# Stick-breaking heads computed in pairs on array halves, with panels and dilated projections dealt anew between the steps

## What was changed

The four heads become two pairs `p`, each of two heads `z`. The two heads of a pair issue their scores alternately, on rows 0 to 63 and 64 to 127 of the array, and their values alternately, on columns 0 to 63 and 64 to 127. Each head of a pair has three banks: the first those it had, the second the two banks that turn blocks elsewhere and the bank of the outputs. The dilated units 5 to 7 get one filling panel instead of two; three panels move to the stick-breaking stage. Four of the eight dilated projections are made between the steps of the pairs, the other four in the first four turns of the projection loop. Eight sigmoids move ahead of the stage. VectorE gates the dilated projections in place and GpSimd adds them from there. The same sums are made.

```diff
-        o += [(f"in_{l}", i) for i in (*range(18), 22, 23, 18, 24, 19, 25, 20, 26, 21, *range(27, 40))]
+        o += [(f"in_{l}", i) for i in (*range(18), 22, 23, 18, 24, 19, 25, 20, 26, 21, *range(27, 37))]
+        o += [(f"proj_dil_{l}", 0)] + [(f"in_{l}", i) for i in range(37, 40)]
+        o += [(f"proj_dil_{l}", m) for m in range(1, 4)]
         for m in range(DC):
-            o += [(f"proj_dil_{l}", m), (f"proj_sb_{l}", m)]
+            o += [(f"proj_dil_{l}", m + 4)] if m < 4 else []
+            o += [(f"proj_sb_{l}", m)]
...
+        def stick_bank(l, p, z, b):
+
+            if b == 2 and z:
+                return bank_o[:, 0:256]
+            return t_banks.of(("stick", l, p, b))[:, :] if z else bank_s[:, b, :]
+
+        def stick_block(l, p, z, kb, first, width):
+
+            b, c0 = place[kb]
+            return stick_bank(l, p, z, b)[:, c0 + first:c0 + first + width]
...
+        def unit_fillers(u):
+            return (2 * u, 2 * u + 1) if u < 5 else (u + 5,)
...
+            def stick_scores(p):
...
+                for kb in (0, 1, 3, 2):
+                    for z in range(2):
+                        rows, w = slice(64 * z, 64 * z + 64), T - kb * P
+                        if p and z == 1 and kb == 2:
+                            pe.wait_ge(*split_lo.upto(("o_stick", l, p - 1)))
+                        m = pe.matmul(stick_block(l, p, z, kb, 0, w), qk[rows, 14 + p, kb * P:(kb + 1) * P],
+                                      qk[rows, 12 + p, kb * P:T], start=kb < 3, stop=False,
+                                      skip_group_check=True)
...
+            def stick_values(p):
+
+                pe.wait_ge(*func.upto(("weights", l, p, 1)))
                 for kb in range(TB):
                     w = T - kb * P
+                    for z in range(2):
+                        head = 768 + (2 * p + z) * HEAD
+                        m = pe.matmul(bank_o[64 * z:64 * z + 64, kb * P:T], v2_tok[:, kb, head:head + HEAD],
+                                      spent[:, z, flat[kb]:flat[kb] + w], start=kb == 0, stop=kb == TB - 1,
+                                      skip_group_check=True)
...
-            for h in range(4):
-                stick_scores(h)
-                x_product(pe, filler(l, 16 + h), taken, filler(l, 16 + h))
-                if h:
-                    stick_values(h - 1)
-                else:
-                    turn_heads(0)
-                    turn_heads(1)
-                stick_weights(h)
-            stick_values(3)
+            fill(13)
+            turn_heads(0)
+            turn_heads(1)
+            fill(14)
+            stick_scores(0)
+            fill(15)
+            fill(16)
+            proj(0, 0)
+            stick_weights(0, 0)
+            stick_weights(0, 1)
+            fill(17)
+            stick_values(0)
+            stick_scores(1)
+            fill(18)
+            fill(19)
+            proj(0, 1)
+            stick_weights(1, 0)
+            stick_weights(1, 1)
+            proj(0, 2)
+            proj(0, 3)
+            stick_values(1)
             for m in range(DC):
+                if m < 4:
+                    proj(0, m + 4)
+                proj(1, m)
...
+            def gate_dilated(m):
+
+                key = (f"proj_dil_{l}", m)
                 rest_ahead(dve, key)
+                dve.wait_ge(*func.upto(("sigmoid", l, m)))
+                dve.wait_ge(*used.upto(panel_of[key]))
+                dve.tensor_tensor(gates[:, m, :], l_banks.of(key)[:, :], gates[:, m, :], ALU.mult).then_inc(
+                    *taken.done(key))
...
-                pool.tensor_tensor(part[:, m % 2, 0, :], part[:, m % 2, 0, :], part[:, m % 2, 1, :], ALU.add).then_inc(
+                y = part[:, m % 2, m // 2 % 2, :]
+                pool.tensor_tensor(y, y, gates[:, m, :], ALU.add).then_inc(
                     *paired.done(("y2", l, m)))
```

More of the change, by code:

```diff
@@ L1843, in mixer_2_pe @@
                 dilated_scores(u)
-                for n in (2 * u, 2 * u + 1):
+                for n in unit_fillers(u):
                     x_product(pe, filler(l, n), taken, filler(l, n))
@@ L1859, in turn_heads, with stick_weights @@
                 m.then_inc(*turned.done(("heads", l, pair)))
-            def stick_scores(h):
-                po, ch = 64 * (h % 2), h // 2
-                if h == 0:
+            def stick_scores(p):
+                if p == 0:
                     pe.wait_ge(*taken.upto(("o", l, n_units - 1)))
                 else:
[L1866 to L1875, removed]
+                    pe.wait_ge(*func.upto(("weights", l, p - 1, 1)))
+                for b in range(2):
+                    claim(pe, t_banks, ("stick", l, p, b), func, ("weights", l, p, 1))
+                for kb in (0, 1, 3, 2):
[6 more added lines that the diff above has]
+                                      skip_group_check=True)
+                m.then_inc(*scored.done((l, "stick", p)))
+            def stick_weights(p, z):
                 pe.wait_ge(loaded["masks"], 16)
@@ L1879, in stick_weights @@
                 pe.wait_ge(loaded["minus"], 16)
-                pe.wait_ge(*shaped.upto(("strict", l, h)))
+                pe.wait_ge(*shaped.upto(("strict", l, p, z)))
                 for kb in range(TB):
-                    bk, c0 = place[kb]
                     w = T - kb * P
-                    pe.matmul(bank_s[:, bk, c0:c0 + P], ident_bf[:, :], masks_f[:, :],
+                    pe.matmul(stick_block(l, p, z, kb, 0, P), ident_bf[:, :], masks_f[:, :],
                               start=False, stop=False, skip_group_check=True)
-                    m = pe.matmul(bank_s[:, bk, c0:c0 + w], suffix[:, :], spent[:, z, flat[kb]:flat[kb] + w],
+                    m = pe.matmul(stick_block(l, p, z, kb, 0, w), suffix[:, :], spent[:, z, flat[kb]:flat[kb] + w],
@@ L1887, in stick_weights @@
                                   start=False, stop=kb == TB - 1, skip_group_check=True)
                     for k2 in range(kb + 1, TB):
-                        w2, c2 = T - k2 * P, c0 + (k2 - kb) * P
-                        pe.matmul(bank_s[:, bk, c2:c2 + w2], minus[:, :], spent[:, z, flat[k2]:flat[k2] + w2],
+                        w2 = T - k2 * P
+                        pe.matmul(stick_block(l, p, z, kb, (k2 - kb) * P, w2), minus[:, :],
+                                  spent[:, z, flat[k2]:flat[k2] + w2],
@@ L1891, in stick_weights @@
                                   start=False, stop=False, skip_group_check=True)
[L1892 to L1896, removed]
-                if h:
-                    pe.wait_ge(*split_lo.upto(("o_stick", l, h - 1)))
+                m.then_inc(*mixed.done(("weights", l, p, z)))
+            def stick_values(p):
+                pe.wait_ge(*func.upto(("weights", l, p, 1)))
@@ L1915, in mixer_2_pe @@
-            stick_values(3)
-            for m in range(DC):
[L1917 to L1922, removed]
+                    for z in range(2):
[3 more added lines that the diff above has]
+                                      skip_group_check=True)
@@ new lines, in stick_values, with fill, proj @@
+                m.then_inc(*mixed.done(("o_stick", l, p)))
+            def fill(n):
+                x_product(pe, filler(l, n), taken, filler(l, n))
+            def proj(f, m):
+                key = (f"proj_{('dil', 'sb')[f]}_{l}", m)
+                bank = claim(pe, l_banks, key, taken, key)
+                product(pe, key, [bank[:, :]], lambda c: [o_hi2[:, 2 * f + c, :]], lambda c: [o_lo2[:, 2 * f + c, :]],
+                        None if m else lambda c: pe.wait_ge(*split_lo.upto(("o_stick" if f else "o", l, c))))
@@ L1967, in round_heads @@
                         t_banks.of(("heads", l, pair))[:, :], TB)[1], ACT.Copy).then_inc(*split_hi.done(("o", l, pair)))
[L1969 to L1984, removed]
-                act.activation(spent[:, z, :], spent[:, z, :], ACT.Ln, bias=1.0).then_inc(
[L1986 to L1995, removed]
@@ L1996, in mixer_2_act, with round_stick, sigmoid, round_fill @@
-            round_stick(3)
+            def round_stick(p):
+                act.wait_ge(*mixed.upto(("o_stick", l, p)))
+                round_value(act, ("o_stick", l, p), o_hi2[:, 2 + p, :], bank_o[:, :])
+            def sigmoid(i):
+                act.wait_ge(*taken.upto((inp, 24 + i)))
+                act.activation(gates[:, i, :], gates[:, i, :], ACT.Sigmoid).then_inc(*func.done(("sigmoid", l, i)))
+            def round_fill(n):
+                round_ahead(act, filler(l, n))
+            def round_proj(f, m):
+                round_ahead(act, (f"proj_{('dil', 'sb')[f]}_{l}", m))
@@ new lines, in magnitudes @@
+            def magnitudes(p):
+                act.wait_ge(*scored.upto((l, "stick", p)))
+                if p:
+                    act.wait_ge(*mixed.upto(("o_stick", l, p - 1)))
+                for z in range(2):
+                    for b, n in enumerate(sizes):
```

(111 more changed lines are left out.)

## The program it belongs to

```python
def stick_breaking_attention(q, k, v):      # swept over 128-query blocks
    def block(args):
        q_blk, b = args
        z = jnp.einsum('bhqd,bhkd->bhqk', q_blk, k).astype(jnp.float32) * (dh ** -0.5)
        qpos = b * Q_BLOCK + jnp.arange(Q_BLOCK)
        past = kpos[None, :] < qpos[:, None]
        log_beta = jax.nn.log_sigmoid(z)
        log_keep = jnp.where(past, jax.nn.log_sigmoid(-z), 0.0)
        after = lax.cumsum(log_keep, axis=3, reverse=True) - log_keep
        w = jnp.where(past, jnp.exp(log_beta + after), 0.0)
        return jnp.einsum('bhqk,bhkd->bhqd', w, vf)
...
def hybrid_mixer(h, w_in, w_proj_dil, w_proj_sb, w_out, cos, sin):
    proj = h @ w_in
...
    gate_dil = jax.nn.sigmoid(proj[..., o2:o3])
    gate_sb = jax.nn.sigmoid(proj[..., o3:])
    y = gate_dil * (o_dil @ w_proj_dil) + gate_sb * (o_sb @ w_proj_sb)
    return y @ w_out
```

## Where the time went without the edit

| | |
|---|---|
| time, median of 3 runs | 2730.58 us (2729.06 to 2734.09) |
| the profiled execution | 2732.37 us, span 2730.5 us |
| TensorE matmul busy | 2600.8 us (95%) |
| VectorE busy | 1320.3 us (48%) |
| ScalarE busy | 969.5 us (36%) |
| GpSimd busy | 200.1 us (7%) |
| first layer, first stick-breaking scores to the output panels | 1075.2 to 1178.9 us |
| the first filling panel behind those scores, 24 products | 1077.5 to 1083.2 us |
| mean granted TensorE clock | 0.977 |
| TensorE's share of the chain that ended last | 89% |

### One profiled run, no edit

How to read it: one execution, slowest core, us unless ns; L and a number is a source line. 1 busy time by engine, 2 the same in 40 slices (tenths; PEclk the granted TensorE clock), 3 DMA queues, 4 the chain that set the end, 5 groups by cost and what they waited for, 6 DMA issues and landing times.

```text
span 2730.5 us, 31052 instructions
## 1 busy us (share of the span) xinstructions
PE 2600.8 (95%) x12563; PEld 2084.2 (76%) x12563; DVE 1320.3 (48%) x1725; ACT 969.5 (36%) x1290; POOL 200.1 (7%) x155
## 2 busy tenths in 40 slices
PE   6997994999999999999999999999999998999998
PEld 6876772788888877678888888888887766888886
DVE  5356995534345343374343454444543426543444
ACT  5354883322233223543222342222412245422222
POOL 0001113300003200010000000000050001000000
PEclk9998996999999999999999999999999999999999
DMA  3117983222224321032222232232332202222222
GB/s 135 62 55 248 408 346 124 93 93 98 95 84 132 98 78 43 14 115 94 98 93 93 87 107 93 93 101 88 122 103 85 64 15 84 94 94 93 100 91 72
DMA packets 88724, 292.35 MB, mean 107 GB/s; under 512 B 11506, under 2 KB 16514, under 8 KB 88322
## 3 DMA queue, kind: packets, MB, share of 16 engines
q1 hardware_dynamic: 81634, 264.10, 28.5%
q0 software_dynamic: 6368, 24.12, 2.3%
q10 hardware_dynamic: 576, 2.10, 0.2%
HBM read 276.12 MB, written 12.58 MB: 106 GB/s over the span
## 4 chain that ended last, share of the span: by engine, by line
PE 89%; DVE 3%; ACT 3%; DMA 2%; issue 2%; POOL 0%; SPq 0%; DVEq 0%; POOLq 0%; ACTq 0%
PE bank_l L468 77%; PE bank_l L1237 2%; PE bank_s L1237 1%; DVE w_lo L442 1%; PE bank_t L468 1%; PE bank_s L1870 1%; ACT w_hi L437 1%; PE bank_s L1886 1%; DMA x_slot_tile<-x_rows,token_of 1%; PE bank_o L1901 1%; PE bank_s L1890 1%; ACT xt_hi_tile L1297 0%; PE bank_t L1813 0%; POOL square_sum L1641 0%; DVE part L2149 0%
## 5 line engine op out<-in xcount | busy, mean ns | idle before, releaser
L468 PE MATMUL bank_l<-xg_hi,w_hi 128*128 128x512 f32 (+1 forms) x2184 | 863.5, 395 | 19.3 <-DVE w_lo L442 15.1
L468 PE MATMUL bank_l<-xg_lo,w_hi 128*128 128x512 f32 (+1 forms) x2184 | 859.9, 394 | 0.0
L468 PE MATMUL bank_l<-xg_hi,w_lo 128*128 128x512 f32 (+1 forms) x2184 | 853.9, 391 | 0.0
L442 DVE TENSOR_TENSOR w_lo<-w_raw,w_hi 128x1024 fp32r<-128x1024 f32 (+2 forms) x440 | 521.0, 1185 | 260.7 <-ACT w_hi L437 259.5
L437 ACT ACTIVATE w_hi<-w_raw 128x1024 fp32r<-128x1024 f32 (+2 forms) x440 | 434.0, 987 | 455.7 <-PE bank_l L468 436.7
L468 PEld LDWEIGHTS bank_l<-xg_hi,w_hi 128*128 128x128 f32 x2184 | 414.5, 190 | 121.9 <-DVE w_lo L442 15.3
L468 PEld LDWEIGHTS bank_l<-xg_lo,w_hi 128*128 128x128 f32 x2184 | 413.9, 190 | 93.1 <-issue 2.4
L468 PEld LDWEIGHTS bank_l<-xg_hi,w_lo 128*128 128x128 f32 x2184 | 415.1, 190 | 90.3
L468 PE MATMUL bank_l<-hid_lo_ff,w_hi 128*128 128x512 f32 x704 | 279.8, 397 | 0.0
L468 PE MATMUL bank_l<-hid_hi_ff,w_lo 128*128 128x512 f32 x704 | 279.7, 397 | 0.0
L468 PE MATMUL bank_l<-hid_hi_ff,w_hi 128*128 128x512 f32 x704 | 279.7, 397 | 0.0
(11 more groups left out here) (337 smaller groups left out, 2485.6 us busy)
## 6 DMA issues: line engine op xcount, KB each, us to landing
w_raw<-in_ff_gate SPq DMA_DIRECT2D x88, 512.0 KB, 3.3
w_raw<-in_ff_up SPq DMA_DIRECT2D x88, 512.0 KB, 3.3
expert_raw<-in_experts SPq DMA_DIRECT2D x81, 512.0 KB, 16.4
w_raw<-in_in SPq DMA_DIRECT2D x80, 512.0 KB, 3.3
w_raw<-in_ff_down SPq DMA_DIRECT2D x64, 512.0 KB, 3.3
w_raw<-in_out SPq DMA_DIRECT2D x24, 512.0 KB, 3.4
w_raw<-in_ff_down SPq DMA_DIRECT2D x32, 384.0 KB, 3.1
y_rows<-y_slot_tile POOLq DMA_DIRECT2D x16, 512.0 KB, 7.0
```

The costliest lines, as they stand in the source:

```text
L442: dve.tensor_tensor(lo, panel_memory(i), hi.bitcast(F32), ALU.subtract).then_inc(*panel_lo.done(i))
L468: done = pe.matmul(dst, w[:, c * cols:(c + 1) * cols], moving, start=c == 0 and n == 0, stop=c == kc - 1 and n == 2)
```

## Forecast, written ahead of the run

TensorE was taken to bound the stick-breaking stage and the projections behind it, in both layers. Overlap 15 + waits 14 + clock 4 - given back 3 = 30 us less, so about 2700 us, range 2682 to 2716.

## Measured

Change in run time: -1.6%.

The changed kernel takes 2684.94 us (median of 4 runs, 2684.58 to 2687.99) against 2729.82 us in the same comparison: ratio 0.9836, 95% interval 0.9819 to 0.9854, so 1.64% faster. The profiled span fell from 2730.5 to 2682.8 us, TensorE's mean granted clock rose from 0.977 to 0.982. Before the first layer's mixer the two traces stand 1.4 us apart; at the last addition to `x` behind the second layer's output panels they stand 2347.32 - 2300.10 = 47.2 us apart. The other 45.8 us therefore fall between these two points, where the change acts. Executions of the kernel before differ with the clock that they were granted: of the eight in the comparison of the experiments, two at a mean clock of 0.982 took 2722.2 and 2722.82 us and one at 0.977 took 2737.38 us.

A forecast was written before the change was run, and what follows sets the result against it.

The forecast's parts named there:

- Overlap: Stick-breaking scores and values: a pair of heads on array halves costs about 2.8 us instead of 4.8; 15 us less.
- Waits: Stick-breaking stage: two and a half panels between a pair's scores and weights cover ScalarE's and VectorE's chain; 14 us less.
- the three that were summed: First layer's TensorE waits on weights, masked values and value exponentials: 4.4 + 1.5 + 1.5 = 7.4 us.
- Clock: Low-clock stretches of TensorE, such as one at 0.76, follow the waits; fewer waits give back about 4 us.
- Given back: Projection loop spared about 4 us a layer, but 24 products (5.7 us) added to the filling: 3 us lost over two layers.
- The way to the other side: Pairs do not overlap; their weights' unbroken run halves TensorE's clock, costing 40 us: near 2740 us; slower given 0.04.

## Looking back

### Why the prediction was right in direction and range and too small by a third

**The outcome and its cause.** The time fell by 44.9 us, 30 us were forecast; 2684.94 us lies 3 us inside the range of 2682 to 2716 us. Two causes of about equal size add up. Two heads on two halves of the array run at the same time: undoing the alternation alone, all else kept, put 14.8 us back. And the new dealing of panels and projections leaves no wait between the heads' steps, and the granted clock stays at full in that stage: the dealing alone, without pairs, took 2707.2 us against 2727.04 us before (0.9919), pairs alone without the dealing 2707.79 us (0.9924), both 0.9836. So either one, added to the other, is worth another 22 to 23 us.

**Overlap, forecast 15 us, measured 18.6 us.** The step that two heads on array halves overlap was right; the size was off. It leaned on a short stretch of the dilated scores, four instructions in 0.70 us where 0.97 us in a row were expected. That ratio alone would make a pair 3.5 us instead of 4.8; the forecast of 2.8 us was a guess beyond it, in the right direction. A pair's scores took 2.36 us and its values 2.30 us, just what one head had taken, with the two heads' instructions starting 0.01 us apart. The rows suggest why the short stretch misled, though no run varied its length: it carries a fixed part. The first instruction of the pair's 512 columns took 0.54 us to the next start, the second of the same length 0.42 us, and the last one of a stretch runs out after its next start. In 0.70 us that is a large part, in 2.36 us a small one. The Trainium skill's page "TensorEngine Tiling (Array Packing)", section "Theoretical Speedup", gives up to twofold for a dimension of 64 or less; the trace agrees and shows the whole factor, two heads in 2.36 us against 2.35 us for one.

**Waits, forecast 14 us, measured 14.7 us** for the three that were summed, and 15.5 us with the small one ahead of the first scores. That the filling between a pair's scores and its weights covers the chain of ScalarE and VectorE was right: in the changed kernel TensorE does not wait once between the steps. The filling is two panels of 24 products and a projection of six, two and a quarter panels and not two and a half. With the pairs kept and the old dealing, TensorE waited 5.5 us at that place behind one panel, and not at all behind two.

**Clock, forecast 4 us, measured 12.1 us.** This is the term that was mis-sized most. It was read from one window of 10 us at 0.76; the mean over the stage was 0.93 in the first layer and 0.91 in the second, 5.2 and 6.9 us. That is the cost in the profiled execution, at a mean clock of 0.977; the executions of the kernel before at 0.982 took about 2722 us, 37 us above the changed kernel, and there the other terms leave about 4 us for the clock (an estimate: 37 - 18.6 - 15.5 + 1.0). No trace shows where their clock fell. The direction of the step was right: the dealing alone, with scores and values still on half the array, ran the 81 us of its stage at 1.00, so the half-filled array by itself does not bring the low clock, and it went when the waits went. Pairs alone kept 8.9 us of waits a layer and 0.95, with suffix matmuls at 2.02 us instead of 1.08 us right behind a wait of 5.5 us. The Trainium skill's page "TensorE: Matmul & The Clock Gate", section "HAM oscillation — how this bites in real kernels", tells of a kernel that falls back to the slow clock because its bursts of matmuls are parted by waits; the traces agree in kind: every slow stretch of the stage began behind a wait, though not every wait was followed by one. No run parts the waits from the thinner work beside them.

**Given back, forecast 3 us, measured about 1 us.** That the projection loop is set by VectorE and GpSimd was right: its turns with two projections kept 3.57 us, and those with one took 2.64 us and up, although TensorE needs 1.39 us for one. The loop became 6.6 and 6.8 us shorter in the two layers rather than 4, against 5.6 us of projections moved ahead of it. The 1.7 us a layer that the first output panel now loses to the last split sum stood in no term of the forecast; that the net came out near it is in part two misses that offset each other.

**The way to the other side**, pairs that do not overlap and a half clock in their weights, did not come about: the pairs' weights ran without a break at a granted clock of 1.00. Its price was also added up wrongly: without the overlap's 15 us, a loss of 40 us ends near 2755 us and not 2740.

### What to carry to other kernels

Sum the granted clock over the whole stage, not over its worst window, before pricing a wait: here 15.5 us of waits went with another 12.1 us of low clock in the profiled execution. When a short stretch is used to size an overlap, take the fixed start and end out of it first. Pairing on array halves and covering waits were worth about the same and added up within the intervals (0.76% and 0.81%, together 1.64%), but pairing needs the more filling behind each pair's scores, since one chain on the other engines now serves two heads: with one panel there it left a wait of 5.5 us, with two none.

### What the runs showed of the hardware

Even with the two heads issued one behind the other, matmuls on the other half of the array began before the first head's had ended: the second head's first started at 1071.61 us, ahead of the last three of the first head (from 1071.71 us), and a pair's scores took 3.97 us instead of 2 x 2.35 us.

In the kernel before, TensorE waited 1.45 us ahead of six of the eight heads' scores. Behind five of these waits a stretch at the half clock followed, in the scores or in the panel behind them, as in these rows of the first layer; behind the one at 1110.41 us none did, and the scores took 2.42 us.

```profile
1092.06 2.86 PE L1870 MATMUL bank_s<-qk 64*128 64x512 f32 x8 [1.45 <-ACT spent L1994]
1127.24 3.90 PE L1870 MATMUL bank_s<-qk 64*128 64x512 f32 x8 [1.45 <-ACT spent L1994]
```

Waits of the same length ahead of the last values (at 1147.25 us, which took 2.37 us as elsewhere) and, with 1.46 us, ahead of the first head's weights had no such effect either. Which waits lower the clock stays open.
